# Expert gates applied at the eviction of y, fp32r scatters by zeros and ones, another order of the last down units, and a split final norm

### What is the reference?

```python
D_MODEL, SEQ, N_EXPERTS, TOP_K, D_FF_EXPERT = 1024, 256, 8, 2, 3584      # float32, DEPTH = 2

def moe(h, w_router, w_gate, w_up, w_down):                              # layer 1
    t = h.reshape(B * S, D)
    logits = (t @ w_router).astype(jnp.float32)
    top_vals, top_idx = lax.top_k(logits, TOP_K)
    weights = jax.nn.softmax(top_vals, axis=-1)
    gates = jnp.sum(jax.nn.one_hot(top_idx, N_EXPERTS) * weights[..., None], axis=1)
    y = jnp.zeros_like(t)
    for e in range(N_EXPERTS):
        y = y + gates[:, e:e + 1] * swiglu(t, w_gate[e], w_up[e], w_down[e])
    return y.reshape(B, S, D)

def reference(x, ...):
    for l in range(DEPTH):
        x = x + mixer(rmsnorm(x, norm_mix_g[l]), ...)
        h = rmsnorm(x, norm_ffn_g[l])
        x = x + (moe(h, ...) if l % 2 else swiglu(h, ...))
    return rmsnorm(x, final_norm_g)
```

### What was edited?

The gates leave the scatter matrix: `pick_g` and `pick_gt` hold zeros and ones. A column of gates by slot is made by four products of one column per pair (`slot_gates`), and ScalarE applies it while y leaves PSUM, rounding to fp32r; VectorE forms the rest (`y_full_lo`, `y_half_lo`). Each scatter product is then two fp32r products. At the end, full down units come ahead of the last two half up units in the load order, and TensorE uses them right behind the last half up units, ahead of the half down units. The final norm is split: VectorE multiplies three quarters by the gain, ScalarE scales them by the inverse root, VectorE does the fourth quarter as before; the result lies in a ring slot, and the branch for experts with too many tokens comes after it. The `decay` constants move to a tile that lives only during the mixers.

```diff
 def expert_plan():
-    return plan + [(role, *u) for role in (HALF, FULL) for u in step_units(STEPS)]
+    down = {role: [(role, *u) for u in step_units(STEPS)] for role in (FULL, HALF)}
+    return plan[:-2] + down[FULL] + plan[-2:] + down[HALF]
...
+        decay = mix_sb("decay", [P, RH * 384])
-        y_full = sb("y_full", [P, DM])
-        y_half = sb("y_half", [P, 512])
+        y_full = sb("y_full", [P, DM], F32R)
+        y_full_lo = sb("y_full_lo", [P, DM], F32R)
+        y_half = sb("y_half", [P, 512], F32R)
+        y_half_lo = sb("y_half_lo", [P, 512], F32R)
-        pick_gt = sb("pick_gt", [P, 512])
+        pick_gt = sb("pick_gt", [P, 512], F32R)
+        gate_slot = small[:, 208:210]
+        final = raw_more[:, 0, :].rearrange("p (t n) -> p t n", t=NT)
...
-                    pool.tensor_scalar(pick_g[:, t, 0:128], slots, rank[:, t, a:a + 1], gates[:, t, a:a + 1],
-                                       ALU.is_equal, ALU.mult).then_inc(gate_picks_made, 1)
+                    pool.tensor_scalar(pick_g[:, t, 0:128], slots, rank[:, t, a:a + 1], None,
+                                       ALU.is_equal).then_inc(gate_picks_made, 1)
...
             def copy_full(s):
                 act.wait_ge(multiplied, full_unit(s, 5) + 1)
-                act.activation(y_full[:, 0:512], bank[4][:, :], ACT.Copy).then_inc(y_copied_act, 1)
+                act.wait_ge(slots_gated, s // EC + 1)
+                for i in range(2):
+                    act.activation(y_full[:, i * 512:(i + 1) * 512], bank[4 + i][:, :], ACT.Copy,
+                                   scale=gate_slot[:, 0:1]).then_inc(y_hi, 1)
             def copy_y_half(s):
-                act.activation(y_half[:, :], bank[6][:, :], ACT.Copy).then_inc(y_half_copied, 1)
+                act.activation(y_half[:, :], bank[6][:, :], ACT.Copy, scale=gate_slot[:, 1:2]).then_inc(y_half_hi, 1)
...
+            for q in range(3):
+                square_quarter(q, SUMMED[3], 12 + 4 * (PAIRS - 1))
+            scale_quarter(0)
+            square_quarter(3, SUMMED[3], 12 + 4 * (PAIRS - 1))
+            scale_quarter(1)
+            scale_quarter(2)
...
-            def copy_full(s):
-                dve.wait_ge(multiplied, full_unit(s, 5) + 1)
-                dve.tensor_copy(y_full[:, 512:1024], bank[5][:, :]).then_inc(y_copied_vec, 1)
+            def rest_y_full(s):
+                for i in range(2):
+                    dve.wait_ge(y_hi, 2 * n + i + 1)
+                    dve.scalar_tensor_tensor(out=y_full_lo[:, half], in0=bank[4 + i][:, :], scalar=gate_slot[:, 0:1],
+                                             in1=y_full[:, half].bitcast(F32), op0=ALU.mult, op1=ALU.subtract)
+            def rest_y_half(s):
+                dve.scalar_tensor_tensor(out=y_half_lo[:, :], in0=bank[6][:, :], scalar=gate_slot[:, 1:2],
+                                         in1=y_half[:, :].bitcast(F32), op0=ALU.mult, op1=ALU.subtract)
...
+            def apply_gain(q):
+                dve.wait_ge(x_updated, 12 + 4 * (PAIRS - 1) + q + 1)
+                dve.tensor_tensor(final[:, t, half], x[:, t, half], gain_last[:, half], ALU.mult)
             for q in range(4):
                 add_scattered(PAIRS - 1, q, FINAL_BANKS[q])
+                if q < 3:
+                    apply_gain(q)
+                if q > 1:
+                    mean_square(4, q - 2)
+            last_norm(4, 3)
...
+            def slot_gates(n):
+                for a, r in ((0, n), (1, NE - 1 - n)):
+                    for t in range(NT):
+                        ins = pe.matmul(bank[3][:, 384 + a:385 + a], pick_g[:, t, a * 128:(a + 1) * 128],
+                                        route[:, 88 + t * NE + r:89 + t * NE + r], start=(t == 0), stop=(t == 1))
             def scatter_full(q, b, start=True, stop=False):
-                return pe.matmul(bank[b][:, :], pick_gt[:, t * P:(t + 1) * P], y_full[:, i * 512:(i + 1) * 512], ...)
+                for y in (y_full, y_full_lo):
+                    ins = pe.matmul(bank[b][:, :], pick_gt[:, t * P:(t + 1) * P], y[:, i * 512:(i + 1) * 512], ...)
...
+                if i == 3:
+                    pe.wait_ge(g_copied, n + 1)
+                    slot_gates(n)
...
+                    if u == (STEPS - 1, 1):
+                        turn_full(STEPS - 1)
                     times_half(*u)
-            turn_full(STEPS - 1)
             pe.wait_ge(full_lo, STEPS)
+            for u in step_units(STEPS):
+                times_full(*u)
             turn_half(STEPS - 1)
             pe.wait_ge(half_copied, STEPS)
             for u in step_units(STEPS):
                 times_half(*u)
-            for q in range(4):
-                scatter_half(q, FINAL_BANKS[q], True, False)
-            for u in step_units(STEPS):
-                times_full(*u)
+            for q in range(3):
+                scatter_full(q, FINAL_BANKS[q], True, False)
+            pe.wait_ge(y_half_rest, PAIRS)
             for q in range(4):
-                scatter_full(q, FINAL_BANKS[q], False, True).then_inc(scattered, 1)
+                if q == 1:
+                    scatter_full(3, FINAL_BANKS[3], True, False)
+                scatter_half(q, FINAL_BANKS[q], False, True).then_inc(scattered, 1)
```

More of the change, by code:

```diff
@@ L100 @@
 NCONST = _at
+KEPT_CONST = CONST["decay"][0]
 def shape_constants():
@@ L264, in trunk @@
             sem(n) for n in "half_used half_acted half_hid half_turned half_copied".split())
-        y_copied_act, y_copied_vec, y_half_copied, scattered = (
-            sem(n) for n in "y_copied_act y_copied_vec y_half_copied scattered".split())
+        y_hi, y_lo, y_half_hi, y_half_rest, scattered, slot_gates_made, slots_gated = (
+            sem(n) for n in "y_hi y_lo y_half_hi y_half_rest scattered slot_gates_made slots_gated".split())
         def u_count(c, turn):
@@ L393, in _ @@
             load_mixer(0, 2, 4)
-            sp.dma_start(const[:, P:], t_in["constants"][:, P:]).then_inc(const_loaded, 16)
+            sp.dma_start(const[:, P:], t_in["constants"][:, P:KEPT_CONST]).then_inc(const_loaded, 16)
+            sp.dma_start(decay[:, :], t_in["constants"][:, KEPT_CONST:]).then_inc(decay_loaded, 16)
             load_mixer(0, 4, MIX_UNITS)
@@ L442, in _, with quarter @@
                     sp.dma_start(gain_last[:, :], t_in["final_norm_g"].unsqueeze(0).broadcast_to([P, DM])).then_inc(last_gain_loaded, 16)
+            def quarter(v, q):
+                return v[:, q // 2, (q % 2) * 512:(q % 2 + 1) * 512]
+            for q in range(4):
+                if q < 3:
+                    sp.wait_ge(act_normed, q + 1)
+                else:
+                    sp.wait_ge(h_normed, 9)
+                sp.dma_start(quarter(out_v, q), quarter(final, q)).then_inc(stored, 16)
             sp.wait_ge(table_made, 1)
@@ L454, in _ @@
                         sp.dma_start(raw[:, k % RAW, :], source).then_inc(raw_loaded[k % RAW], 16)
-            for q in range(4):
-                sp.wait_ge(h_normed, 8 + q + 1)
-                half = slice((q % 2) * 512, (q % 2 + 1) * 512)
-                sp.dma_start(out_v[:, q // 2, half], h[:, q // 2, half]).then_inc(stored, 16)
+                sp.wait_ge(stored, 16 * 4)
+                for q in range(4):
+                    sp.wait_ge(h_normed, 9 + q + 1)
+                    sp.dma_start(quarter(out_v, q), quarter(final, q)).then_inc(stored, 16)
+                sp.wait_ge(stored, 16 * 8)
             sp.wait_ge(stored, 16 * 4)
@@ L537, in _ @@
                 if n:
-                    pool.wait_ge(g_turned, n)
+                    pool.wait_ge(slot_gates_made, n)
                 for t in range(NT):
                     a, b = n, NE - 1 - n
-                    pool.tensor_scalar(pick_g[:, t, 0:128], slots, rank[:, t, a:a + 1], gates[:, t, a:a + 1],
-                                       ALU.is_equal, ALU.mult).then_inc(gate_picks_made, 1)
-                    pool.tensor_scalar(pick_g[:, t, 128:256], slots_twice, rank[:, t, b:b + 1], gates[:, t, b:b + 1],
-                                       ALU.is_equal, ALU.mult).then_inc(gate_picks_made, 1)
+                    pool.tensor_scalar(pick_g[:, t, 0:128], slots, rank[:, t, a:a + 1], None,
+                                       ALU.is_equal).then_inc(gate_picks_made, 1)
+                    pool.tensor_scalar(pick_g[:, t, 128:256], slots_twice, rank[:, t, b:b + 1], None,
+                                       ALU.is_equal).then_inc(gate_picks_made, 1)
                 if n + 1 < PAIRS:
@@ L552, in _ @@
                                            ALU.is_equal).then_inc(picks_made, 1)
+            inverse_rms(4)
             pool.wait_ge(table_made, 1)
@@ L559, in _ @@
                     pool.wait_ge(x_gathered, j * 2 + 4 * PAIRS)
+                    pool.wait_ge(slot_gates_made, PAIRS)
                     pool.wait_ge(g_turned, j + PAIRS)
@@ L572, in _ @@
                                            ALU.is_equal, ALU.mult).then_inc(gate_picks_made, 1)
-            inverse_rms(4)
```

(133 more changed lines are left out.)

26 lines of the change are left out of this document (12 added, 14 removed).

### Where does the old version spend its time?

How to read it: one execution, slowest core, us unless ns; L and a number is a source line. 1 busy time by engine, 2 the same in 40 slices (tenths; PEclk the granted TensorE clock), 3 DMA queues, 4 the chain that set the end, 5 groups by cost and what they waited for, 6 DMA issues and landing times.

```text
span 1297.3 us, 16313 instructions
## 1 busy us (share of the span) xinstructions
PE 1254.3 (97%) x6681; PEld 895.8 (69%) x6681; DVE 751.6 (58%) x725; ACT 600.4 (46%) x646; POOL 87.3 (7%) x94
## 2 busy tenths in 40 slices
PE   8999999998999899999999999999999999999996
PEld 6977999997987555666655666655566666566552
DVE  6986445445994745555555555555555555554543
ACT  5465433445363545555543445454445554344442
POOL 2510000000430300000000000000000000000000
PEclk9999999999999899999999999999999999999999
DMA  9613555553400899999999999999999999899991
GB/s 372 226 67 125 189 178 190 186 179 123 165 2 1 351 421 428 427 429 427 427 428 378 427 428 426 427 428 383 414 425 427 427 427 427 371 424 428 427 427 72
DMA packets 36309, 419.44 MB, mean 323 GB/s; under 512 B 5802, under 2 KB 6032, under 8 KB 6928
## 3 DMA queue, kind: packets, MB, share of 16 engines
q1 hardware_dynamic: 36240, 418.49, 78.6%
HBM read 417.43 MB, written 1.05 MB: 323 GB/s over the span
## 4 chain that ended last, share of the span: by engine, by line
PE 82%; DMA 8%; DVE 7%; ACT 2%; issue 1%; SPq 0%; DVEq 0%; POOL 0%; ACTq 0%
PE bank L1655 20%; PE bank L1675 12%; PE bank L1374 12%; PE bank L1661 10%; PE bank L1680 6%; PE bank L1582 5%; PE bank L1360 4%; DMA raw<-in_experts 4%; PE bank L1455 3%; DMA raw_more<-in_experts 3%; DVE w_lo L1222 3%; PE bank L1638 1%; PE bank L1715 1%; PE bank L1709 1%; ACT w_hi L748 1%
## 5 line engine op out<-in xcount | busy, mean ns | idle before, releaser
L1222 DVE TENSOR_TENSOR w_lo<-raw,w_hi 128x2048 fp32r<-128x2048 f32 x106 | 240.7, 2290 | 116.8 <-ACT w_hi L748 116.3
L748 ACT ACTIVATE w_hi<-raw 128x2048 fp32r<-128x2048 f32 x106 | 201.0, 1913 | 103.8 <-DMA raw<-in_experts 62.4
L1655 PE MATMUL bank<-w_hi,t_hi 128*128 128x512 f32 x448 | 181.4, 405 | 7.7 <-DVE w_lo L1222 7.5
L1222 DVE TENSOR_TENSOR w_lo<-raw_more,w_hi 128x2048 fp32r<-128x2048 f32 x62 | 141.0, 2290 | 72.6 <-ACT w_hi L748 72.2
L318 DVE TENSOR_TENSOR w_lo<-raw,w_hi 128x2048 fp32r<-128x2048 f32 x59 | 138.0, 2343 | 72.3 <-ACT w_hi L314 72.3
L1655 PE MATMUL bank<-w_lo,t_hi 128*128 128x512 f32 x448 | 177.9, 397 | 0.0
L1655 PE MATMUL bank<-w_hi,t_lo 128*128 128x512 f32 x448 | 177.8, 397 | 0.0
L748 ACT ACTIVATE w_hi<-raw_more 128x2048 fp32r<-128x2048 f32 x62 | 117.4, 1912 | 61.4 <-DMA raw_more<-in_experts 39.4
L314 ACT ACTIVATE w_hi<-raw 128x2048 fp32r<-128x2048 f32 x59 | 112.8, 1914 | 52.1 <-PE bank L1582 31.3
L1374 PE MATMUL bank<-t_hi,w_hi 128*128 128x256 f32 x416 | 118.3, 284 | 5.0 <-DVE t_lo L912 5.0
L1675 PE MATMUL bank<-raw,t_half 128*64 128x512 f32 x528 | 120.6, 595 | 0.0
(11 more groups left out here) (260 smaller groups left out, 1913.1 us busy)
## 6 DMA issues: line engine op xcount, KB each, us to landing
raw<-in_experts SPq DMA_DIRECT2D x101, 2048.0 KB, 14.4
raw_more<-in_experts SPq DMA_DIRECT2D x66, 2048.0 KB, 14.7
raw<-in_w_in SPq DMA_DIRECT2D x18, 1024.0 KB, 5.8
raw<-in_ffn_w_gate SPq DMA_DIRECT2D x11, 1024.0 KB, 4.9
raw<-in_ffn_w_up SPq DMA_DIRECT2D x11, 1024.0 KB, 5.0
raw<-in_ffn_w_down SPq DMA_DIRECT2D x11, 1024.0 KB, 4.9
raw<-in_w_out SPq DMA_DIRECT2D x8, 1024.0 KB, 5.1
raw<-in_experts SPq DMA_DIRECT2D x2, 1024.0 KB, 6.1
```

Source lines behind the costliest of these rows:

```text
L748: act.activation(w_hi[:, c % SPLIT, :], raw_slot(m), ACT.Copy).then_inc(hi_done, 1)
L1222: dve.tensor_tensor(w_lo[:, c % SPLIT, :], raw_slot(AT[FULL, s, block]), w_hi[:, c % SPLIT, :].bitcast(F32), ALU.subtract).then_inc(lo_don ...
L1655: ins = pe.matmul(bank[i][:, :], t, w[b][:, k, i, :], start=(block == 0 and k == 0 and (a, b) == (0, 0)), stop=(block == 3 and k == 1 and ...
```

### What were the times without the change?

| | before |
|---|---|
| median of 3 runs | 1300.59 us (1298.47 to 1300.65) |
| profiled execution, time | 1299.21 us |
| profiled execution, span | 1297.3 us |
| PE (TensorE matmul) busy | 1254.3 us, 97% |
| DVE (VectorE) busy | 751.6 us, 58% |
| ACT (ScalarE) busy | 600.4 us, 46% |
| POOL (GpSimd) busy | 87.3 us, 7% |
| read from HBM | 417.43 MB |
| granted TensorE clock, mean | 0.99 |

### What happened to the run time?

New time over old: 0.9935, so faster.

| | before | after |
|---|---|---|
| median (5 runs each) | 1300.59 us (1298.34 to 1300.85) | 1291.62 us (1289.73 to 1293.19) |
| ratio, 95% interval | | 0.9935 [0.9923, 0.9947] |
| profiled execution, time | 1299.21 us | 1291.8 us |
| profiled execution, span | 1297.3 us | 1290.0 us |
| first expert load issued at | 426.12 us | 428.25 us |

9.0 us faster by the medians, where 14.6 were forecast; the time lies in the range of 1281 to 1293, near its slow end. The profiled execution came to the expert stage 2.1 us later than the one of before, and was 9.4 us shorter from there on.

What follows compares the result with a forecast made beforehand. TensorE was taken to set the pace in the expert stage, with transfers able to follow. From 1300.6 us, 9.6 in the middle and 5.2 in the tail were taken off, giving 1285.8; predicted 1286 us, range 1281 to 1293.

Steps and rivals of the forecast that it cites:

- Main cause: Expert stage: TensorE sets the pace, busy for all 50 us between 900 and 950.
- The middle: Scatters at three pair ends: 3.8 us saved each, some 0.6 given back to gate products; 3.2 each, 9.6 in all.
- Room for the transfers: Expert stage: transfers pause 4.3 us for each pair, more than the 3.2 us saved, so they can follow.
- The tail: From the last half up units to the end: first addition 5.0 us sooner, 5.2 us saved in all.
- the gain products only take what the shorter norm frees: Kernel's end, from the first addition: VectorE's row of additions and gain products takes 10.9 against 11.1 us.
- longer rows on VectorE would delay the splits: Three pair ends and tail: TensorE waits some 5 us at each, ending near 1305 us; chance of slower 0.03.
- transfers bind and only the tail gains: Expert stage: transfers at 427 GB/s bind, so only the end gains; 1295 us, no chance of its own given.

### Why was the prediction right in direction and too large?

**Main cause, right.** The gain is mainly TensorE's own work taken away at three scatters in the expert stage, where TensorE has next to no idle time. With the last down units and the final norm put back, so that the fp32r scatters and gates were left (with the branch's later place and the moved `decay` constants), the kernel took 1291.8 us against 1300.8 before and 1291.6 with the whole change. In the second pair the scatter step fell from 36.26 to 33.20 us.

**The middle, forecast at 9.6 us, gave 6.3: the term was mis-sized.** The down units of the last full step began 1243.88 - 426.12 = 817.8 us after the first expert load before, and 1239.67 - 428.25 = 811.4 us after. Two sizes were off. The forecast set a scatter quarter at 1.91 us before and at four fp32r products of 0.23 us, 0.93 us, after, and so saved 3.8 us a scatter. Measured in one way on both sides, from the first scatter product to the next weight product, a quarter took 2.00 us before and 1.22 after, and the scatter step of the second pair saved 3.06. What it missed is the change between 128 and 64 rows. It lengthens two spacings by 0.1 us each, so two changes a quarter cost 0.4 us, before as after; the 1.91 held part of that, the 0.93 none, and the 3.8 us for four quarters at most 0.1. And the forecast took the gate products as 0.6 us at three pair ends; they hold 0.79 us in each of four pairs, since the last pair needs its gates too. By sizes as measured the middle is 3 x 3.06 - 4 x 0.79 = 6.0 us. These are the down units that end the middle, in the chain before and after:

```profile
1243.88 5.84 PE bank L1661 x24
```

```profile
1239.67 5.85 PE bank L1727 x24
```

**Room for the transfers, right, with a remainder.** The forecast held that transfers, which paused 4.3 us at a pair end, could follow a stage that gets shorter by less than that. Their pause shrank to 1.8 us at the second pair's end, and TensorE's waits between 520 and 1240 us rose from 1.5 to 2.3 us of idle. With a quarter of each later expert unit not loaded, the two kernels lay 8.3 us apart, not further than with full loads (9.0). The room for a next step looks small: without the gate products (3.2 us of work) the stage became only 1.1 us shorter in the trace, as waits rose from 2.4 to 4.4 us, though the medians differ by 2.8 us.

**The tail, forecast at 5.2 us, gave about 3.1.** Full down units ahead of the half ones hide the activations' waits and the eviction of `y_full`, as forecast; with the old order put back the kernel took 1294.5 us, 2.9 more. To the first addition 5.0 us were forecast. The way from the last half up unit fell from 17.26 to 12.72, by 4.5 us, where 12.2 had been forecast; the first half scatter took 0.8 us instead of 0.4, and the full down units 5.8 instead of 5.6. From these 4.5 us goes the full turn (four products that turn the full expert's activations, 0.6 us). Before, it ran while TensorE waited anyway; now it stands ahead of that unit, on the path, which the forecast put at nothing: 3.9 us are left. Behind the first addition the forecast had 10.9 us against 11.1, and it is 11.8. Three gain products of 0.69 us stand between the additions on VectorE, so the last addition starts 4.2 us after the first instead of 2.6, and the inverse root of the second half of the tokens waits for it. The step that failed is the one that the gain products only take what the shorter norm frees: with the norm left to VectorE alone this part took 10.7 us and the kernel 1290.1 us.

**The rivals.** One was that longer rows on VectorE would delay the splits and stop TensorE for some 5 us at a pair end. It did not come about: TensorE waited 0.3 and 0.5 us for `act_lo` (the small part of the split activations) in two of the three scatter steps, where the kernel before had one such wait of 0.6 us, and with a quarter of each later load not made, and VectorE's rows unchanged, it did not wait at all there. The other was that transfers bind and only the tail gains. It is refuted by the kernel with the tail's order and the norm put back, which kept the whole gain within the spread of the runs.

**The sum.** 6.3 in the middle and 3.1 in the tail are 9.4 us, the distance of the traces from the first expert load to the end; the medians have 9.0. The profiled executions show 7.3, because the one after the change came to the expert stage 2.1 us later. It is mostly not work of the change. At about 303 us, ahead of the expert stage, the execution after was still 0.4 us ahead of the one before. Then 24 products took 7.37 us instead of 5.84, at a granted clock of 0.77 instead of 1.00 (rows in the last section). With the same front, the kernel without the gate products took 5.84 us for them and began the expert stage at 425.67 us, ahead of the 426.12 us before the change. Over all five experiments with the changed front the stage began between 425.67 and 429.80 us, with the front of before at 425.81, and 13 runs of the kernel before alone spread from 1299.2 to 1303.5 us. Moving the `decay` constants back was not tried.

### What carries over to other kernels?

Replacing a float32 product by two fp32r ones pays where TensorE is the pacing engine, but small products must be priced with their surroundings: a change of the row tile's height cost 0.2 us each way here, and a row of one-column float32 products 0.1 us a record, which took a third of what the scatters saved. A cost that both kernels have, as the change of height here, must stand on both sides of the difference or on neither. Read the room of the second resource (here the transfers' pause) before removing work, and again afterwards, since the next saving may in part turn into a wait. At the end of a kernel, find the engine in whose order the last result stands, and put nothing ahead of it that only shortens a later step.

### What did the runs show of the hardware?

The granted clock falls in some executions and not in others behind the same idle time. The first place is ahead of the expert stage. Chain and busy time by window of the changed kernel, then the window of the same 24 products in the kernel without the gate products, and the chain of the kernel before:

```profile
303.19 7.37 PE bank L1648 x24
```

```profile
303.19:310.56 7.37, 7.36 (x24) 5.69 (x26) 2.28 (x5) 1.76 (x5) 0.54 (x1) 0.77 0.03 13
```

```profile
303.29:309.13 5.84, 5.84 (x25) 4.53 (x26) 2.28 (x5) 1.77 (x5) 0.54 (x1) 1.00 0.04 15
```

```profile
303.55 5.84 PE bank L1582 x24
```

In all eight traces TensorE sat idle for 2.4 us just before these products. In three of them, all with the changed front, the clock was then 0.77 and the products took 7.37 to 7.40 us; in the other five, three of which have the same front, it was 1.00 and they took 5.83 to 5.85 us.

The second place is the tail. Timeline of the kernel with the scatters alone, with that stretch by windows, and then the kernel before in its own stretch:

```profile
1265.79 0.46 PE L1757 MATMUL bank<-const,gact_half 64*128 64x64 f32 x4 [1.55 <-DVE act_lo L1264]
1266.72 5.32 PE L1741 MATMUL bank<-raw,act_half 128*64 128x512 f32 x16 [0.47 <-ACT act_half L792]
```

```profile
1266.72:1272.04 5.32, 5.32 (x17) 1.50 (x17) 3.54 (x2) 3.54 (x2) 0.00 (x0) 0.68 0.00 0
```

```profile
1271.00:1276.00 5.00, 4.11 (x20) 1.38 (x20) 2.24 (x3) 4.28 (x4) 0.00 (x0) 1.00 0.00 0
```

Both had TensorE idle for 1.55 and 0.47 us just before. In the first the granted clock was 0.68 over the stretch, partly the lower level of 1.2 GHz and partly 2.4 GHz, and 16 records took 5.32 us; in the second it was 1.00, and they took 3.65 us. The Trainium skill, TensorE: Matmul & The Clock Gate, What's actually happening, puts the level down to how busy TensorE has been recently; these executions show that such a fall may come or stay away at the same place of nearly the same program, for 1.5 to 1.7 us. Differences of one or two microseconds between single executions should not be explained by the change.
